# Weight blocks issued ahead of the small parameter loads, the gate product behind the first block, the cumulative sum behind the fourth

### Which function is being tuned?

```python
def hybrid_mixer(h, w_in, ml_b_if, ...):          # h: RMS-normed input, (1, 256, 1024)
    z = h @ w_in                                  # columns q, k, v, o (512 each), if_pre (8), rx, rgate (512 each)
    if_pre = z[..., 2048:2056] + ml_b_if          # input and forget gates of 4 heads
    ht = mlstm_chunkwise(q, k, v, if_pre[..., :4], if_pre[..., 4:])
    y_ml = sigmoid(o) * (_rms(ht) * ml_norm_g)
    xc = causal_depthwise_conv(rx, rg_conv_w, rg_conv_b)
    hr = rg_lru(xc, rg_w_a, rg_b_a, rg_w_x, rg_b_x, rg_lam)   # log_a = -8 * r * softplus(-lam)
    y_rg = _rms(hr * gelu(rgate)) * rg_norm_g
    return concatenate([y_ml, y_rg]) @ w_out

# inside mlstm_chunkwise, chunks of 128 positions:
    log_f = log_sigmoid(f_pre)
    b = cumsum(log_f, axis=-1)                    # the sum over time
    d_log = b[:, None] - b[None, :] + log_i[None, :]
```

### What was edited?

SyncE issues x, the rows of `norm_mix_g`, then weight blocks; the gate columns of layer 0 come behind the second block, the other parameter rows behind the third, the gate columns of layer 1 and the router behind the sixth. The small tile is split in two parts accordingly: the part of layer 0 is cast behind the second block's cast, the rest behind the cast of the eighth block (`j == 3` in ScalarE's loop), with VectorE's part of it behind the subtraction of the sixth block. The parameter rows are transposed in two pieces. In both layers the first block's product stands before the gate product, the small transposes (`small_back`) behind the second block, and the sum over time behind the fourth. ScalarE casts the first block before it makes the high part of the activations, and VectorE subtracts it before the low part; the mean of squares of a tile in layer 0 is one operation over 1024 columns. GpSimd makes `ident` and `eps_c` first, and its own loads wait for casts. TensorE has further small products on `ident` at the start (`keep_warm`).

```diff
--- before.py
+++ after.py
@@ -236,12 +236,14 @@
         used = sem("unit_used")
 
         x_loaded = [sem(f"x_loaded{t}") for t in range(TT)]
-        rows_loaded, small_loaded = sem("rows_loaded"), sem("small_loaded")
+        rows_loaded, rest_rows_loaded = sem("mix_gain_rows_loaded"), sem("rest_rows_loaded")
+        small_loaded, rest_small_loaded = sem("first_gate_columns_loaded"), sem("rest_small_loaded")
         bias_loaded, gain_loaded = sem("gate_bias_loaded"), sem("ml_gain_loaded")
         block_loaded, final_loaded = sem("block_loaded"), sem("final_gain_loaded")
         consts_s, block_zero, small_zero = sem("consts"), sem("block_zero"), sem("small_zero")
         pool_own, dve_own, act_own = (Counted(sem(n)) for n in ("pool_own", "dve_own", "act_own"))
         rows_T, pcol_s = sem("rows_transposed"), sem("pcol_ready")
+        first_consts = sem("eps_and_identity")
         small_hi_s, small_lo_s = sem("small_hi_s"), sem("small_lo_s")
 
         resid_ready, std_ready, xn_ready = sem("resid_ready"), sem("std_ready"), sem("xn_ready")
@@ -328,7 +330,9 @@
                     eng.dma_start(t[GB * h:GB * h + GB, :, GB * h:GB * h + GB],
                                   w[l].rearrange("(k h) i j -> h i k j", h=2)[h]).then_inc(block_loaded, 16)
 
-        small_cols = lambda i: small_raw[:, i * KD * E:(i + 1) * KD * E].rearrange("p (k n) -> p k n", k=KD)
+        small_at = lambda i: (i + 2) % 3 * KD * E
+        small_cols = lambda i: small_raw[:, small_at(i):small_at(i) + KD * E].rearrange("p (k n) -> p k n", k=KD)
+        SMALL0 = small_at(0)
 
         block = ctx.enter_context(nc.Block())
 
@@ -347,18 +351,25 @@
             def mixer(l, base):
                 for j in range(MIX_UNITS + OUT_UNITS):
                     load(base + j, mix_cols(l, j), KD if j < MIX_UNITS else 2)
+                    if l == 0 and j == 1:
+                        sp.dma_start(small_cols(0), deep(w_in[0])[:, :, 4 * ML:4 * ML + 2 * H]).then_inc(small_loaded, 16)
+                    if l == 0 and j == 2:
+                        param_rows(PARAMS[1:], rest_rows_loaded)
+                    if l == 0 and j == 5:
+                        sp.dma_start(small_cols(1), deep(w_in[1])[:, :, 4 * ML:4 * ML + 2 * H]).then_inc(rest_small_loaded, 16)
+                        sp.dma_start(small_cols(LAYERS), deep(moe_w_router[0])).then_inc(rest_small_loaded, 16)
 
             for t in range(TT):
                 sp.dma_start(resid[:, t, :], x_v[:, t, :]).then_inc(x_loaded[t], 16)
 
-            at = 0
-            for _, src, n in PARAMS:
-                flat = src.rearrange("l j c -> (l j c)") if len(src.shape) == 3 else src.rearrange("l c -> (l c)")
-                sp.dma_start(prow[at:at + LAYERS * n, :], flat.rearrange("(k p) -> k p", p=P)).then_inc(rows_loaded, 16)
-                at += LAYERS * n
-            for l in range(LAYERS):
-                sp.dma_start(small_cols(l), deep(w_in[l])[:, :, 4 * ML:4 * ML + 2 * H]).then_inc(small_loaded, 16)
-            sp.dma_start(small_cols(LAYERS), deep(moe_w_router[0])).then_inc(small_loaded, 16)
+            def param_rows(params, signal):
+
+                for name, src, n in params:
+                    at = FIRST[name][0]
+                    flat = src.rearrange("l j c -> (l j c)") if len(src.shape) == 3 else src.rearrange("l c -> (l c)")
+                    sp.dma_start(prow[at:at + LAYERS * n, :], flat.rearrange("(k p) -> k p", p=P)).then_inc(signal, 16)
+
+            param_rows(PARAMS[:1], rows_loaded)
             mixer(0, MIX0)
 
 
@@ -430,18 +441,19 @@
         def _(pool):
             g = nc.gpsimd
             g.memset(small_raw[:, SMALL:], 0.0).then_inc(small_zero, 1)
+            g.memset(eps_c, EPS)
+            pool_own.after(pool, g.memset(ident[:, :], 0.0))
+            g.affine_select(out=ident[:, :], in_=ident[:, :], compare_op=ALU.not_equal, fill=1.0, base=0, pattern=[[-1, P]],
+                            channel_multiplier=1).then_inc(first_consts, 1)
             g.memset(block_a[:, :, :], 0.0).then_inc(block_zero, 1)
             g.memset(block_x[:, :, :], 0.0).then_inc(block_zero, 1)
-            g.memset(ident[:, :], 0.0)
             g.memset(tri[:, :], 1.0)
             g.memset(ones[:, :], 1.0)
             g.memset(last[:, :], 0.0)
-            g.memset(eps_c, EPS)
             g.memset(zero8, 0.0)
             g.memset(x_pad[:, :, 0:CONV_PAD], 0.0)
             pool_own.after(pool, g.memset(acausal[:, :], 0.0))
             sel = lambda t, **kw: g.affine_select(out=t[:, :], in_=t[:, :], **kw)
-            sel(ident, compare_op=ALU.not_equal, fill=1.0, base=0, pattern=[[-1, P]], channel_multiplier=1)
             sel(tri, compare_op=ALU.is_ge, fill=0.0, base=0, pattern=[[1, P]], channel_multiplier=-1)
             sel(last, compare_op=ALU.not_equal, fill=1.0, base=1 - P, pattern=[[0, P]], channel_multiplier=1)
             sel(acausal, compare_op=ALU.is_ge, fill=NEG, base=0, pattern=[[-1, P]], channel_multiplier=1)
@@ -449,9 +461,11 @@
             g.iota(iota[:, :], pattern=[[1, P]], base=0, channel_multiplier=0,
                    allow_small_or_imprecise_dtypes=True).then_inc(consts_s, 1)
 
+            pool.wait_ge(hi_done, 1)
             for l in range(LAYERS):
                 pool.dma_start(if_bias[:, l, :], ml_b_if[l].partition_broadcast(P)).then_inc(bias_loaded, 16)
             pool.wait_ge(block_zero, 2)
+            pool.wait_ge(hi_done, 3)
             load_blocks(pool, 0)
             for l in range(LAYERS):
                 pool.dma_start(gain_row[:, l * ML:(l + 1) * ML], ml_norm_g[l].partition_broadcast(P)).then_inc(gain_loaded, 16)
@@ -537,8 +551,10 @@
                     if m == 0:
                         act.wait_ge(x_loaded[t], 16)
                         if t == 0:
-                            act.wait_ge(consts_s, 1)
-                        std_tile(t)
+                            act.wait_ge(first_consts, 1)
+                        act_own.after(act, a.activation(xn[:, t, :], resid[:, t, :], ACT.Square, scale=float(D) ** -0.5,
+                                                        accum_out=msq[:, t, 0]))
+                        a.activation(std[:, t:t + 1], msq[:, t, 0], ACT.Sqrt, bias=eps_c).then_inc(std_ready, 1)
                     else:
                         std_tile(t, lambda h: act.wait_ge(resid_ready, 4 * (m - 1) + 2 * t + h + 1))
 
@@ -566,12 +582,11 @@
             def mixer(l, base):
                 if l == 0:
                     norm_std(0)
-                    act.wait_ge(small_loaded, 16 * (LAYERS + 1))
-                    act.wait_ge(small_zero, 1)
-                    a.copy(small_hi[:, :], small_raw[:, :]).then_inc(small_hi_s, 1)
+                    hi(base)
                     norm_hi(0, 0, "mix")
-                    hi(base)
                     hi(base + 1)
+                    act.wait_ge(small_loaded, 16)
+                    a.copy(small_hi[:, SMALL0:], small_raw[:, SMALL0:]).then_inc(small_hi_s, 1)
                 else:
                     hi(base + 1)
                     norm_std(2 * l)
@@ -605,14 +620,18 @@
 
                 evac(0)
                 hi(base + 4)
-
+                evac(1)
                 act.wait_ge(nabs_s, l + 1)
                 a.activation(e_f, nabs, ACT.Exp).then_inc(ef_s, 1)
+                hi(base + 5)
                 act.wait_ge(lamn_s, l + 1)
                 a.activation(lam_e, lam_n, ACT.Exp).then_inc(lame_s, 1)
-                for j in range(1, 5):
+                for j in range(2, 5):
                     evac(j)
                     hi(base + j + 4)
+                    if l == 0 and j == 3:
+                        act.wait_ge(rest_small_loaded, 32)
+                        a.copy(small_hi[:, 0:SMALL0], small_raw[:, 0:SMALL0]).then_inc(small_hi_s, 1)
                 evac(5)
 
                 act.wait_ge(expin_s, l + 1)
@@ -852,17 +871,22 @@
                 if l == 0:
                     for t in range(TT):
                         norm_tile(0, t)
+                    lo(base)
+                    norm_lo(0, 0, "mix")
+                    lo(base + 1)
                     dve.wait_ge(small_hi_s, 1)
-                    v.tensor_tensor(small_lo[:, :], small_raw[:, :], small_hi[:, :].bitcast(F32),
+                    v.tensor_tensor(small_lo[:, SMALL0:], small_raw[:, SMALL0:], small_hi[:, SMALL0:].bitcast(F32),
                                     ALU.subtract).then_inc(small_lo_s, 1)
-                    norm_lo(0, 0, "mix")
-                    lo(base)
                 else:
                     norm_lo(2 * l, l, "mix")
-                lo(base + 1)
+                    lo(base + 1)
+                lo(base + 2)
                 transpose_small(l + 1)
-                lo(base + 2)
                 lo(base + 3)
+                if l == 0:
+                    dve.wait_ge(rows_T, 2)
+                    v.tensor_copy(pcol[:, LAYERS * KD:], ps[:, 6, LAYERS * KD:PROWS]).then_inc(pcol_s, 1)
+                    dve.wait_ge(pcol_s, 2)
 
```

(44 more changed lines are left out.)

### What does the profiler show before the change?

How to read it: one execution, slowest core, us unless ns; L and a number is a source line. 1 busy time by engine, 2 the same in 40 slices (tenths; PEclk the granted TensorE clock), 3 DMA queues, 4 the chain that set the end, 5 groups by cost and what they waited for, 6 DMA issues and landing times.

```text
span 1438.8 us, 20474 instructions
## 1 busy us (share of the span) xinstructions
PE 1399.6 (97%) x7521; PEld 1205.7 (84%) x7521; DVE 1148.5 (80%) x936; ACT 950.8 (66%) x821; POOL 65.5 (5%) x80
## 2 busy tenths in 40 slices
PE   6998999999999999999999999999999999999997
PEld 6997999998998788888888888888888888888885
DVE  5876544446785888988988898898888898889887
ACT  5474433436564677877777777787777777777775
POOL 2021000000000020000000000000000000002000
PEclk9999999999999999999999999999999999999998
DMA  9644655556307889999999999999999999999992
GB/s 280 231 132 154 205 176 175 175 184 190 124 2 253 317 280 396 392 394 377 371 396 384 374 365 394 386 360 393 383 364 395 385 358 384 393 368 369 393 395 119
DMA packets 210232, 437.48 MB, mean 304 GB/s; under 512 B 10792, under 2 KB 58000, under 8 KB 210192
## 3 DMA queue, kind: packets, MB, share of 16 engines
q1 hardware_dynamic: 205776, 423.28, 81.1%
q0 software_dynamic: 4416, 13.65, 2.6%
HBM read 429.03 MB, written 7.87 MB: 304 GB/s over the span
## 4 chain that ended last, share of the span: by engine, by line
PE 89%; DVE 4%; ACT 4%; DMA 2%; issue 1%; SPq 0%; ACTq 0%; DVEq 0%
PE ps L1241 84%; DVE w_lo L799 2%; PE ps L1547 2%; ACT w_hi L528 1%; DMA raw<-in_moe_w_gate 1%; DMA raw<-in_w_in 1%; ACT xn L550 1%; PE ps L1503 0%; DVE num_s L988 0%; DVE xn L806 0%; PE ps L1362 0%; PE ps L1494 0%; PE ps L1400 0%; PE ps L1372 0%; PE ps L1352 0%
## 5 line engine op out<-in xcount | busy, mean ns | idle before, releaser
L799 DVE TENSOR_TENSOR w_lo<-raw,w_hi 128x2048 fp32r<-128x2048 f32 x398 | 910.3, 2291 | 153.7 <-ACT w_hi L528 152.7
L528 ACT CAST w_hi<-raw 128x2048 fp32r<-128x2048 f32 x398 | 760.9, 1915 | 211.4 <-PE ps L1241 201.9
L1241 PE MATMUL ps<-w_hi,u_hi 128*128 128x512 f32 (+1 forms) x1056 | 405.3, 384 | 3.7 <-DVE w_lo L799 2.6
L1241 PE MATMUL ps<-w_lo,u_hi 128*128 128x512 f32 (+1 forms) x1056 | 399.0, 378 | 0.0
L1241 PE MATMUL ps<-w_hi,u_lo 128*128 128x512 f32 (+1 forms) x1056 | 398.2, 377 | 0.0
L1241 PE MATMUL ps<-w_hi 128*128 128x512 f32 x1072 | 332.2, 391 | 0.0
L1241 PEld LDWEIGHTS ps<-w_hi,u_hi 128*128 128x128 f32 x1056 | 199.0, 188 | 41.8 <-DVE w_lo L799 6.2
L1241 PEld LDWEIGHTS ps<-w_hi 128*128 128x128 f32 x1072 | 199.6, 188 | 40.1
L1241 PEld LDWEIGHTS ps<-w_lo,u_hi 128*128 128x128 f32 x1056 | 198.9, 188 | 37.5
L1241 PEld LDWEIGHTS ps<-w_hi,u_lo 128*128 128x128 f32 x1056 | 199.2, 189 | 34.8
L1241 PE MATMUL ps<-w_lo,w_hi 128*128 128x512 f32 x536 | 209.0, 390 | 0.0
(11 more groups left out here) (278 smaller groups left out, 762.3 us busy)
## 6 DMA issues: line engine op xcount, KB each, us to landing
raw<-in_moe_w_up SPq DMA_DIRECT2D x112, 1024.0 KB, 8.1
raw<-in_moe_w_down SPq DMA_DIRECT2D x111, 1024.0 KB, 7.6
raw<-in_moe_w_gate SPq DMA_DIRECT2D x110, 1024.0 KB, 7.5
raw<-in_w_in SPq DMA_DIRECT2D x24, 1024.0 KB, 8.6
raw<-in_ffn_w_gate SPq DMA_DIRECT2D x11, 1024.0 KB, 5.5
raw<-in_ffn_w_up SPq DMA_DIRECT2D x11, 1024.0 KB, 5.7
raw<-in_ffn_w_down SPq DMA_DIRECT2D x11, 1024.0 KB, 4.9
raw<-in_w_out SPq DMA_DIRECT2D x8, 1024.0 KB, 4.9
```

The source lines that it names most:

```text
L528: a.copy(w_hi[pair(n)][:, :], raw[raw_of(n)][:, :]).then_inc(hi_done, 1)
L799: v.tensor_tensor(w_lo[pair(n)][:, :], raw[raw_of(n)][:, :], w_hi[pair(n)][:, :].bitcast(F32), ALU.subtract).then_inc(lo_done, 1)
L1241: ins = T.matmul(out_ap, lhsT, rhs, start=first and n == 0, stop=final and n == PASSES - 1)
```

### How fast was the old version?

| | |
|---|---|
| median of 3 runs | 1439.89 us (1439.84 to 1442.02) |
| profiled execution | 1440.38 us, span 1438.8 us |
| TensorE (PE) busy | 1399.6 us, 97% of the span |
| VectorE (DVE) busy | 1148.5 us, 80% |
| ScalarE (ACT) busy | 950.8 us, 66% |
| granted TensorE clock, mean | 0.995 |
| chain that ended last | PE 89%, DVE 4%, ACT 4%, DMA 2%, issue 1% |

### Did it help?

New time over old: 1.0019, so close to no change.

| | before | after |
|---|---|---|
| median, 20 runs each | 1439.49 us (1438.79 to 1442.02) | 1442.36 us (1440.85 to 1444.95) |
| ratio | | 1.0019, 95% interval 1.0012 to 1.0025 |
| profiled execution, time / span | 1440.38 / 1438.8 us | 1440.9 / 1439.1 us |
| PE / DVE / ACT busy | 1399.6 / 1148.5 / 950.8 us | 1401.6 / 1147.5 / 950.0 us |
| granted TensorE clock, mean | 0.995 | 0.997 |

The kernel is slower by 2.9 us, 0.19%.

What follows compares the result with a forecast made beforehand. The start before the change was taken as bound by the first weight block's load. Terms of -7.3, +7.9 and +0.2 summed to +0.8 us, giving 1440.7 us, range 1437.3 to 1444.0.

Steps and rivals of the forecast that it cites:

- the gain: Layer 0 start: first block issued near 2.4 us, fourth ending near 40.3 instead of 47.6; 7.3 us gained.
- the half clock: In the 4 us idle before layer 0's diagonal, absorbed in the wait; in non-waiting work, most of the 0.21 slower chance.
- VectorE resumes 3.2 us behind the end of the fourth block and the selection follows 21.8 us behind it: Layer 0 behind the fourth block: VectorE waits for ScalarE's small cast, resumes 3.2 us later; TensorE gets the selection near 62.1.
- Net +0.6 us at the selection of layer 0: TensorE gets layer 0's selection near 62.1 instead of 60.88; the projection's copy, waited for 0.6 us before, is done: +0.6 us.
- The sum over time one block later delays VectorE by 1.5 us in layer 1, for 0 to +0.3: Layer 1: cumulative sum one block later delays VectorE 1.5 us, selection ready just as TensorE arrives; 0 to +0.3 us.

### Why the prediction came out right, and which steps were off

The prediction was 1440.7 us, a small loss of 0.8 us; 1442.36 was measured, a loss of 2.9 us against 1439.49, inside its range but 2.1 us more than forecast. Its mechanism was right: a gain up to the end of the fourth block, taken back by VectorE behind it. Two terms were off, both to the same side: the gain was put 1.4 us too high, and the half clock at nothing.

The main cause is a wait on VectorE. Behind its sixth subtraction VectorE has to make the low part of small columns that only layer 1 uses, and ScalarE casts them only after evacuating the fourth block and casting the eighth. VectorE stood idle for 6.64 us there (the hold, below), and everything from the decay logarithm to the chunk-end selection came late. With this one operation moved behind the tenth subtraction, and nothing else altered, the changed kernel took 1435.16 us, 0.9971 of the kernel before, and TensorE passed the selection at 55.87 us instead of 62.90. With a wait for the cast of the eighth block put at the same place of the kernel before, VectorE was held for 9.4 us and the kernel took 1447.55 us, 7.9 us more than without; in its trace 6.4 us of that are there behind the selection, and 1.2 go with a half clock later. So the early weight blocks do what they should, and the hold takes back more than they give.

Point by point:

- *The first block is issued at 2.4 us and its products start near 13.5; the fourth block ends 7.3 us earlier.* The issue was at 2.42, but the block landed at 9.75, not 8.5; its products began at 14.92, and the fourth block ended at 41.67 instead of 47.6. The gain was 5.9 us: this term was too large by 1.4 us, nearly all of it the landing time. Of the gain, 2.8 us come from the clock, which the prediction does not name: the first block's products took 8.57 us before, at a granted clock of 0.66 behind 3.6 us of idle time, and 5.8 after, at 1.00.
- *VectorE resumes 3.2 us behind the end of the fourth block and the selection follows 21.8 us behind it.* VectorE resumed at 44.51, 2.8 us behind, and the selection passed at 62.90, 21.2 us behind. Right, to 0.6 us.
- *Net +0.6 us at the selection of layer 0.* The products of q and k behind the selection began at 63.29 instead of 61.54, +1.75, and at the start of the dense channel mixer the kernel's trace is 1.58 us behind that of the kernel before. Most of the miss is that of the first step; the shorter chain on VectorE gives 0.6 back, and 0.4 are the selection's own product, which before was done while TensorE had to wait for the projection's copy anyway.
- *A half clock in the idle stretch is absorbed in the same wait.* Right for that stretch: the clock was 0.51 at 51.2 to 53 us and the sixth block still ended 2.2 us early. Missed for the others. In the trace of another execution of the same kernel TensorE was idle for 2.8 us in front of the first block, the clock was then 0.57 from 15 to 19 us, and the fourth block ended 1.5 us later; another dip, 0.66 at 144 to 148 us, came at the start of the channel mixer. With small products sized to the idle stretches the kernel took 1441.42 us with clocks of 0.997 to 0.998, against 1442.36 and, on another chip, 1444.62 with 0.992 to 0.994. So of the 2.9 us, about 1.6 are the hold net of the gain. Most of the remaining 1.3 is likely the clock (0.9 by the run with fitted small products), but its size is not shown: those sets ran on different chips, and TensorE's wait for a weight block in the last expert (0.4 us in the profiled execution of the kernel before, none in that of the changed kernel, 0.7 in another of the same kernel) also moves the time from one execution to the next. The prediction priced the clock only as a chance of being slower, not in its sum.
- *The sum over time one block later delays VectorE by 1.5 us in layer 1, for 0 to +0.3.* The price was right (the traces before and after are 1.6 us apart ahead of layer 1's mixer and 1.6 behind it), but the reason was wrong. With the sum put back behind the third block the wait for the selection in layer 1 was still 0.80 us. By the trace, VectorE is late there for the gate values, which come one block later with the small transposes; from them on it works without a gap. No run put the transposes back.

The Trainium skill, page "TensorE: Matmul & The Clock Gate", Part 1, says that TensorE's default state is the throttled one, that activity releases it, and that the same kernel shows a different number of slow products from run to run. The traces agree: the same eight transposes took 1.92 us in one execution and 1.09 in another, and every dip stood behind a stretch in which TensorE was idle or only partly busy.

### What carries over to other kernels?

When a load is split so that its first part comes early, ask on every engine where the rest is handled: an operation nobody needs for hundreds of microseconds, put into an in-order list behind a wait on another engine, here cost 7 us at the selection, more than the early loads had gained. Move such leftovers to a place where their input has long been made. And read a gain at the next point where the engines meet: TensorE was 5.9 us ahead at the end of its fourth block and 1.6 us behind when it began the seventh. A profile of one execution can also miss most of a small loss: the two profiled executions were 0.5 us apart, the medians 2.9.

### What did the runs show of the hardware?

- The same program had two openings. The first tile's eight transposes took 1.92 or 1.09 us, and of these two executions the one with the slow opening was the quicker: TensorE's small products then lasted until the first block was ready, and the clock stayed at 1.00; after the quick opening TensorE idled for 2.8 us and ran the first block at 0.57. The granted clock reads 1.00 in the stretch from 7 to 12 us in both, so it does not show the slow pace of the opening; the durations do. Four further traces have the same start of the program: two were slow (1.91 us) and had no dip at 15 us; two were quick, and the clock fell to 0.66 in the one with the same small products and stayed at 1.00 in the one with five more in front of the first block.
- The kernel before had a dip of its own: behind 3.6 us of idle time its first block ran at a clock of 0.66, 8.57 us instead of 5.8.
- With idle stretches filled with small products the spread of the times was narrower, 1.8 us (1440.36 to 1442.20, 11 runs) against 4.1 us (1440.85 to 1444.95, 20 runs on another chip), with the selection as late in both (62.97 and 62.90 us).
